# One query-and-choice job per tile and head, three of the last v rows on VectorE, and the final norm inside the last layer's program

**Profiler page.** How to read it: one execution, slowest core, us unless ns; L and a number is a source line. 1 busy time by engine, 2 the same in 40 slices (tenths; PEclk the granted TensorE clock), 3 DMA queues, 4 the chain that set the end, 5 groups by cost and what they waited for, 6 DMA issues and landing times. The chain is left out here.

```text
span 2011.4 us, 18777 instructions
## 1 busy us (share of the span) xinstructions
PE 1654.8 (82%) x5687; PEld 877.0 (44%) x5693; DVE 1335.4 (66%) x3042; ACT 446.8 (22%) x1034; POOL 1028.1 (51%) x1198
## 2 busy tenths in 40 slices
PE   6999986989987777777889898868998777777776
PEld 3887745445432222222358776444444222222222
DVE  4966656988987544444379665488998975444443
ACT  1133321222222211111111322212222231111112
POOL 4000002777777777777440000047777777777772
PEclk9999988999999999999989988989999999999998
DMA  9670307999999999999987503279999999999996
GB/s 363 220 243 1 126 5 247 410 409 404 408 400 407 409 409 410 410 410 410 366 313 267 184 1 126 81 271 410 408 406 399 407 410 410 409 410 410 409 410 254
DMA packets 210036, 646.72 MB, mean 322 GB/s; under 512 B 19014, under 2 KB 30626, under 8 KB 209954
## 3 DMA queue, kind: packets, MB, share of 16 engines
q0 software_dynamic: 147456, 536.94, 67.3%
q1 hardware_dynamic: 60948, 108.03, 15.1%
q10 hardware_dynamic: 1552, 0.78, 0.1%
HBM read 644.63 MB, written 1.05 MB: 321 GB/s over the span
## 5 line engine op out<-in xcount | busy, mean ns | idle before, releaser
L1784 PE MATMUL pair<-scratch,nsa 128*128 128x512 f32 x2048 | 982.4, 610 | 271.4 <-DMA scratch<-in_peer_v_dram,idx_cur 232.6
L1283 DVE CUSTOM_DVE_ANT_0 scratch<-scratch,pair 128x1024 f32<-128x1024 f32 x512 | 608.5, 1219 | 334.3 <-DMA scratch<-in_peer_u_dram,idx_cur 330.3
L1784 PEld LDWEIGHTS pair<-scratch,nsa 128*128 128x128 f32 x2048 | 357.0, 190 | 888.1 <-ACT nsa L823 467.4
L525 POOL DMA_INDIRECT scratch<-in_peer_u_dram,idx_cur x512 | 490.8, 959 | 180.5 <-issue 132.7
L525 POOL DMA_INDIRECT scratch<-in_peer_v_dram,idx_cur x512 | 482.5, 942 | 166.6 <-issue 118.8
L823 ACT ACTIVATE nsa<-ident,act_w 128x128 f32<-128x128 f32 x512 | 204.8, 401 | 919.6 <-PE pair L1784 892.0
L535 POOL COPY idx_cur<-idx_all 128x8 int32<-128x8 int32 x64 | 12.7, 199 | 583.7 <-DVEq L1264 583.5
L1385 PE MATMUL pair<-hT,wring 128*128 128x256 f32 x640 | 143.3, 386 | 0.4 <-DMA wring<-in_w_in_dram 0.4
L1385 PEld LDWEIGHTS pair<-hT,wring 128*128 128x128 f32 x640 | 124.1, 194 | 19.0 <-issue 1.0
L1733 PE MATMUL pair<-wring,mixT 128*128 128x512 f32 x128 | 56.3, 596 | 5.4 <-DVE mixT L1178 3.7
L1529 PE MATMUL pair<-scratch 128*128 128x128 f32 x448 | 57.8, 288 | 0.0
(11 more groups left out here) (327 smaller groups left out, 1537.5 us busy)
## 6 DMA issues: line engine op xcount, KB each, us to landing
scratch<-in_ada_w_dram SPq DMA_DIRECT2D x32, 1024.0 KB, 13.4
wring<-in_w_in_dram SPq DMA_DIRECT2D x20, 1024.0 KB, 9.9
wring<-in_ada_w_dram SPq DMA_DIRECT2D x16, 1024.0 KB, 8.2
wring<-in_w_out_dram SPq DMA_DIRECT2D x8, 1024.0 KB, 13.9
wring<-in_peer_wq_dram SPq DMA_DIRECT2D x8, 1024.0 KB, 6.4
scratch<-in_peer_u_dram,idx_cur POOLq DMA_INDIRECT x512, 8.9
scratch<-in_peer_v_dram,idx_cur POOLq DMA_INDIRECT x512, 9.7
scratch<-in_peer_wq_dram SPq DMA_DIRECT2D x4, 1024.0 KB, 6.4
```

The lines of the kernel that those rows point to most:

```text
L525: pool.indirect_dma_start(ring[:, k, :], None, table, bass.IndirectOffsetOnAxis(ap=idx_cur[:, at:at + 1], axis=0))\
L1283: dve.tensor_tensor_reduce(out=row, in0=row, in1=h_psum[t][:, :], scale=1.0, scalar=0.0, op0=ALU.mult, op1=ALU.add, accum_out=hid[:, b * G ...
L1784: ins = mm(bank[2 * t + c][:, :], diag[k % 2], v_ring[:, k, c * 512:(c + 1) * 512], start=False, stop=False, skip_group_check=True)
```

**Old kernel.**

| | before |
|---|---|
| median of three runs | 2016.79 us |
| the profiled execution's own time | 2013.16 us |
| its span | 2011.4 us |
| PE busy | 1654.8 us (82%) |
| DVE busy | 1335.4 us (66%) |
| ACT busy | 446.8 us (22%) |
| POOL busy | 1028.1 us (51%) |
| gathers (queue q0) | 147456 packets, 536.94 MB, 67.3% of 16 DMA engines |
| all DMA | 646.72 MB, mean 322 GB/s |

**Reference program.**

```python
def _peer(h, wq, k1, k2, u, v):            # D = 1024, PEER_QDIM = 256, PEER_TOPK = 16, 8 heads
    def chunk(hc):                         # 128 tokens
        q = (hc @ wq).reshape(PEER_CHUNK, PEER_HEADS, PEER_QDIM)
        s1 = jnp.einsum('chd,nd->chn', q[..., :half], k1)
        s2 = jnp.einsum('chd,nd->chn', q[..., half:], k2)
        v1, i1 = lax.top_k(s1, PEER_TOPK)
        v2, i2 = lax.top_k(s2, PEER_TOPK)
        cand = (v1[..., :, None] + v2[..., None, :]).reshape(PEER_CHUNK, PEER_HEADS, PEER_TOPK * PEER_TOPK)
        sc, ci = lax.top_k(cand, PEER_TOPK)
        e = (jnp.take_along_axis(i1, ci // PEER_TOPK, axis=-1) * PEER_KEYS
             + jnp.take_along_axis(i2, ci % PEER_TOPK, axis=-1))
        gw = jax.nn.softmax(sc, axis=-1)
        hid = jnp.einsum('chkd,cd->chk', u[e], hc)
        act = jax.nn.gelu(hid, approximate=False) * gw
        return jnp.einsum('chk,chkd->cd', act, v[e])
    return lax.map(chunk, h.reshape(-1, PEER_CHUNK, D)).reshape(B, T, D)

    for l in range(DEPTH):
        ...
        x = x + g1 * (mix @ w_out[l])
        h2 = _rmsnorm(x, norm2_g[l]) * (1.0 + sc2) + sh2
        x = x + g2 * _peer(h2, peer_wq[l], peer_k1[l], peer_k2[l], peer_u[l], peer_v[l])
    return _rmsnorm(x, final_g)
```

**Change tried.**

- The queries, scores and choices are 16 jobs, one per tile and head (`JOBS`: tile, head, the group behind which it is chosen), each with 128-token queries; the choices of both tiles are spread to group 23.
- The first job's query and scores are issued on TensorE ahead of the last output product (tile 1, second half), and its `choose` on VectorE ahead of that product's addition and of tile 1's normalisation.
- The first head pair's query weights lie in the other half of the scratch buffer and are loaded later; the first 8 u gathers no longer wait for the second query, and the first 8 v gathers wait for tile 1's first two queries and follow all u gathers of group 1.
- In the last group of each layer VectorE multiplies and adds the first three v row sets itself; TensorE does five.
- The final norm is part of the last layer's block. Tile 0's is done amid tile 1's gathers, tile 1's at the end; the last barrier and the separate block are gone.
- PSUM banks are assigned anew, and 26 of the 32 groups are unrolled (16 on TensorE before).

```diff
--- before.py
+++ after.py
@@ -45,7 +45,7 @@
...
-EARLY_PLACES = [2, 3, *EARLY, CH_PEER]
+EARLY_PLACES = [2, 3, *EARLY, None, CH_PEER]
 RING_CHUNKS = [i for i in range(len(CHUNKS)) if i != SPARE and i not in EARLY_PLACES]
...
+SUM_BANK = (0, 6)
+JOBS = [(0, 0, -1), (0, 1, -1), (0, 2, 1), (0, 3, 3), (0, 4, 5), (1, 0, 6), (0, 5, 7), (0, 6, 9), (1, 1, 10),
+        (0, 7, 11), (1, 2, 13), (1, 3, 15), (1, 4, 17), (1, 5, 19), (1, 6, 21), (1, 7, 23)]
+EARLY_QUERIES = [(1, 0), (1, 1)]
+ROLLING = [n for n, (t, h, _) in enumerate(JOBS) if (t, h) not in EARLY_QUERIES]
+ONE_BANK, LATE_QUERIES = 9, 11
+UNROLLED = 26
+DVE_ROWS = 3
+def jobs_behind(g):
+    return [n for n, (_, _, at) in enumerate(JOBS) if at == g]
 class Steps:
@@ -153,7 +168,7 @@
         act_w = sb("act_w", 2 * GROUP)
         pair = [ctx.enter_context(nc.psum_tensor(f"pair{i}", [P, 1024], F32)) for i in range(4)]
         bank = [pair[i // 2][:, (i % 2) * 512:(i % 2 + 1) * 512] for i in range(8)]
-        h_psum = [pair[3], pair[2]]
+        h_psum = [pair[3], pair[1]]
         x3 = cut(x_sb, 0, T, D)
...
@@ -406,7 +439,7 @@
                             n = EARLY_PLACES.index(i)
                             if i == CH_PEER:
-                                sp.wait_ge(z_ready, 1)
+                                sp.wait_ge(y_psum, 1)
                             elif n >= 4:
...
-                        if i == CH_OUT:
-                            load_chunk(CH_PEER)
...
                         if i == CH_PEER - 1:
+                            load_chunk(CH_PEER)
...
+                    if l == DEPTH - 1:
+                        sp.wait_ge(gain_used, 2)
+                        sp.dma_start(gain[:, :], a["final_g"].rearrange("(a d) -> a d", a=1).to_broadcast([P, D]))\
+                          .then_inc(final_in, 16)
+                        for t in range(T):
+                            sp.wait_ge(out_ready, t + 1)
+                            sp.dma_start(out[0, t * P:(t + 1) * P, :], tok3[:, t, :]).then_inc(out_done, 16)
+                        sp.wait_ge(out_done, 16 * T)
...
-                        sp.wait_ge(streamed, B_PEER + PEER_HEADS)
+                        sp.wait_ge(keys_scored, len(JOBS))
...
                     for g in range(NG):
                         pool.wait_ge(idx_ready, g + 1)
                         for k in range(GROUP):
-                            if g == 0 and k == 4:
-                                pool.wait_ge(streamed, B_PEER + 2)
                             gather(u_rows, u_ring, u_landed, u_used, g, k)
-                            if k == GROUP - 1 and g < NG - 1:
-                                copy_indices(g + 1)
-                            if g:
+                            if g == 0 and k == GROUP - 2:
+                                copy_indices(1)
+                            if g > 1:
+                                if k == GROUP - 1 and g < NG - 1:
+                                    copy_indices(g + 1)
                                 gather(v_rows, v_ring, v_landed, v_used, g - 1, k)
+                        if g == 1:
+                            pool.wait_ge(q1_psum, 2)
+                            for k in range(GROUP):
+                                if k == GROUP - 1:
+                                    copy_indices(2)
+                                gather(v_rows, v_ring, v_landed, v_used, 0, k)
...
+                    query_copy(0)
+                    h_copy(0)
+                    query_copy(1)
                     act.wait_ge(x_added, 4)
                     squares(1, 1)
                     root(1, 1)
-                    q_psum = [bank[2 + i][:, :].rearrange("p (i s) -> p i s", i=2) for i in range(2)]
-                    act.wait_ge(q0_psum, 1)
-                    act.activation(peer_q[0][:, :, 0:P], q_psum[0][:, :, 0:P], ACT.Copy).then_inc(q0_ready, 1)
...
+                    exponentials(0)
+                    query_copy(2)
+                    hT_copies(1, 1, (0, 1))
+                    for i in range(2):
+                        act.wait_ge(q1_psum, i + 1)
+                        act.activation(peer_q[2 + i], bank[2 + i][:, 0:256].rearrange("p (i s) -> p i s", i=2),
+                                       ACT.Copy).then_inc(q1_ready, 1)
+                    exponentials(1)
...
+                    def final_squares(t):
+                        act.wait_ge(final_x, t + 1)
+                        act.activation(tok3[:, t, :], x3[:, t, :], ACT.Square,
+                                       accum_out=stat[:, 74 + t:75 + t]).then_inc(final_ssq, 1)
+                    def final_sqrt(t):
+                        act.wait_ge(final_inv, t + 1)
+                        act.activation(stat[:, 80 + t:81 + t], stat[:, 78 + t:79 + t], ACT.Sqrt).then_inc(final_root, 1)
+                    for g in range(UNROLLED):
+                        experts(g, g % 2, [n for n in jobs_behind(g + 2) if n in ROLLING])
+                        if g == TG + 2 and l == DEPTH - 1:
+                            final_squares(0)
+                        elif g == TG + 6 and l == DEPTH - 1:
+                            final_sqrt(0)
+                        if g == TG - 4:
                             h_copy(1)
-                        experts(2 * h + 1, 1)
-                        if h < PEER_HEADS - 3:
-                            query_copy(h + 3)
-                    with act.Fori(TG // 2, NG // 2) as i:
+                        for n in jobs_behind(g):
+                            exponentials(n)
+                    with act.Fori(UNROLLED // 2, NG // 2 - 1) as i:
                         for b in range(2):
                             experts(2 * i + b, b)
+                    experts(NG - 2, 0)
+                    gelu(NG - 1, 1)
+                    act.wait_ge(act_ready, NG)
+                    for k in range(DVE_ROWS, GROUP):
+                        act.wait_ge(v_used, GROUP * (NG - 1) + RING + max(k - DVE_ROWS - 1, 0))
+                        act.activation(diag[k % 2], ident[:, :], ACT.Copy,
+                                       scale=act_w[:, GROUP + k:GROUP + k + 1]).then_inc(diag_ready, 1)
+                    if l == DEPTH - 1:
+                        final_squares(1)
+                        final_sqrt(1)
                 @block.vector
...
+                    for n in range(B_OUT, B_OUT + 3):
+                        add_out(n)
...
+                    def normalise(n):
+                        t, h, _ = JOBS[n]
+                        at = (t * PEER_HEADS + h) * TOPK
+                        w, total = wexp[:, at:at + TOPK], stat[:, 72:73]
+                        dve.wait_ge(wexp_exp, n + 1)
+                        s.then(dve.tensor_reduce(total, w, AXX, ALU.add))
+                        s.then(dve.reciprocal(total, total))
+                        s.then(ts(w, w, total, None, ALU.mult))
...
+                        ins = tt(x3[:, t, :], x3[:, t, :], yg, ALU.add)
+                        if l == DEPTH - 1:
+                            ins.then_inc(final_x, 1)
+                        else:
+                            s.then(ins)
+                    def final_root_mean(t):
+                        dve.wait_ge(final_ssq, t + 1)
+                        s.then(ts(stat[:, 76 + t:77 + t], stat[:, 74 + t:75 + t], 1.0 / D, RMS_EPS, ALU.mult, ALU.add))
+                        dve.reciprocal(stat[:, 78 + t:79 + t], stat[:, 76 + t:77 + t]).then_inc(final_inv, 1)
+                    def final_norm(t):
+                        dve.wait_ge(final_root, t + 1)
+                        dve.wait_ge(final_in, 16)
+                        stt(out=tok3[:, t, :], in0=x3[:, t, :], scalar=stat[:, 80 + t:81 + t], in1=gain[:, :],
+                            op0=ALU.mult, op1=ALU.mult).then_inc(out_ready, 1)
...
                     dve.sem_inc(u_used, RING)
-                    choose(0, 0)
-                    normalise(1, slice(0, 1))
-                    for h in range(PEER_HEADS):
-                        if h < PEER_HEADS - 1:
-                            choose(0, h + 1)
-                        experts(2 * h, 0, 0)
-                        choose(1, h)
-                        if h == PEER_HEADS - 1:
-                            dve.sem_inc(choice_ready, TG)
-                        experts(2 * h + 1, 1, 0)
-                        if h < PEER_HEADS - 1:
-                            normalise(h + 2, slice(h + 1, h + 2))
-                        else:
-                            normalise(h + 2, slice(PEER_HEADS, 2 * PEER_HEADS))
+                    choose(0)
+                    add_out(B_OUT + 3)
+                    normalise(0)
+                    choose(1)
+                    for g in range(UNROLLED):
+                        dots(g, g % 2, g // TG)
+                        for n in jobs_behind(g - 1):
+                            if n > 0:
+                                normalise(n)
+                        if g == 1:
+                            choose(2)
```

(156 more changed lines are left out.)

151 lines of the change are left out of this document (45 added, 106 removed).

**Predicted.** The gather was taken to set the time, its 16 DMA engines busy throughout at 408 to 410 GB/s. Savings of 18 + 3 + 5.2 + 3 + 3.7 = 33 us off 2016.8 gave 1984 us, range 1974 to 1997.

**After the run.** Change in run time: -0.65%.

The changed kernel takes 2000.9 us (median of nine runs, 1994.7 to 2010.8); the kernel before, run beside it, 2015.0 us (nine runs, 2006.6 to 2020.9). The ratio is 0.9935, 95% interval 0.9912 to 0.9958: faster by 0.65%, about 14 us.

The account below looks back on a forecast made before the run.

Parts of the forecast that it names:

- Start of the first dots: Layer 1's ramp: query and choose moved ahead of tile 1's last output product start the dots 9 us earlier.
- Its walk along VectorE: Layer 1: scores near 1300, choose near 1310, then tile 1's addition and normalisation (about 6 us), second choose, dots near 1326.
- The ramp's worth at the end of the gather: Gather: 9 us per layer from earlier dots (18), plus 1.5 per layer from choices spread over 24 groups (3).
- The hole in the DMA: DMA's idle share just ahead of the first dots (share 0.23) should largely vanish; no size of its own.
- The tail: After the last dot: three of nine 1.74 us rows moved to VectorE save 5.2 us in the last layer, 3 in layer 0.
- The final norm: After x complete: separate block's start (1.5), tile 0's square (1.0) and scaling (1.2) leave the 10.9 us path: 3.7 us.
- The strongest way to the other side: Amid the gather: new gather order and unrolled code lose 0.8 us in each of 52 groups, 42 us; slower had 0.02.

Follow-up runs that it names:

- four profiled kernels: Changed kernel, 2000.9 us; with first job after last output product, 2003.57; that plus tile 1's queries before second job's, 2011.67; changed with half query weights of heads 4-7, 2000.12.
- the three of the old kind: Kernel before, 2015.0 us; it with half the query weight rows of heads 4 to 7 left out, 2014.34 us; it with the moved loading alone, 2015.0 us.
- a fifth changed kernel: Changed kernel with no rows on VectorE, TensorE doing all eight v rows of the last group: 2004.57 us, one run.

**Why the prediction was wrong.**

**The main cause of what was measured.** The kernel became 14 us faster because the dots with u start 9 us sooner in each layer, and the gather ends 6.9 and 6.2 us sooner with them (694.5 and 695.0 to 687.6 and 688.8 us, counted from the addition of tile 0's second output half), and because the final norm gives 3.9 us and the tail, from the last dot to the finished y, 2.0; some 4 to 5 us of this went with a lower clock. The main part of the 9 us is that VectorE no longer waits about 6 us between its first two choices for an exponential, which stood behind a 7.07 us query of both tiles: 5.8 and 5.6 us (layers 0 and 1). Another 1.9 us lie ahead of the first choice's indices, where VectorE no longer waits for tile 1's transposes (1.2 us) and copies them (0.69 us), and 1.2 and 1.5 us come from the early first job. Two runs show that the order and size of TensorE's and ScalarE's work ahead of the first dots sets this: with the first job put back behind the last output product the first dot came only 1.2 and 1.5 us later and the kernel took 2003.6 us; with tile 1's transposes and queries also put ahead of the second job's query, it came another 4.6 and 4.3 us later, the last dot 3.4 and 4.1 us later, and the kernel took 2011.7 us. What is left between that and the kernel before, 3.1 us at the first dot, was read from the traces and not isolated.

**Start of the first dots: right by its size, not by its reason.** The prediction put the first dot 9 us earlier, and it was 8.9 and 9.0. Its walk along VectorE came true too: on the kernel before's time scale it had the scores near 1300, the first choice done near 1310 and the first dot near 1326, and counted from tile 0's addition they came at 1299.9, 1309.4 and 1325.9. But it gave the gain to the first job's place ahead of the last output product. That place brings the first indices 7 us forward, and then tile 1's addition and normalisation fill the time before the second choice. The prediction had itself written down that VectorE "then adds the last output part and normalises tile 1", and missed that the kernel before idled 6.1 us at the same place, between its first two choices.

**The ramp's worth at the end of the gather: mis-sized.** Booked were 9 us per layer and 1.5 us more from choices spread over more groups, 21 us in all; measured were 13.1 us. This is the step that failed most: it took every microsecond won at the first dot to be won at the last, and then added some. From the first dot to the last it takes 2.0 and 2.9 us more than before, not 1.5 us less. In layer 1 the kernel before lost DMA rate in one place (403 and 401 GB/s from 1500 to 1600 us), and the changed one loses it in another (397 GB/s from 1750 to 1800 us), where the last choices of tile 1 now are: the bubbles moved. The rest of the 2 to 3 us was not isolated. It is not the moved load of weights and the earlier first u gathers (alone in the kernel before they left the last dot at 694.6 and 694.7 us). It is not the query weights, which now meet the first u gathers: with 2 MB of them left out the engines idled at 113 GB/s behind the first dot and the last dot came 0.3 and 0.1 us later.

**The hole in the DMA: it vanished as forecast, and that was worth nothing.** The prediction set the idle DMA just ahead of the first dots (busy share 0.23) beside its 9 us, as what should largely vanish. The window that it read begins 0.14 us behind the first dot; the same stretch has a share of 1.02 now. Filling it is worth nothing, as the run just named shows: a ring slot is free only when a dot has used it, so the first dot sets the clock for the gather, full engines or not.

**The tail: mis-sized, 8.2 us booked, 2.0 measured.** The prediction took TensorE's 1.74 us per row off three times. The rows have to land first: TensorE now idles 3.1 us until the fourth lands, 5.2 us after the last dot. With all eight rows on TensorE the stage from the last dot to y took 16.5 us, with three on VectorE 13.9 us in layer 1 and 15.5 us in layer 0: 2.6 and 1.0 us. The rest of the change took 0.8 us per layer of it back (16.5 against 15.7 us before), since ScalarE makes the last group's first weight matrix later than it did. In layer 0 the granted clock fell during the stage, after TensorE's pause, and five rows took 10.52 us in place of 8.82. The window of that stage in the changed kernel, and the same of layer 1 (us, then busy us of PE, PEld, DVE, ACT, POOL, the granted clock, DMA share, GB/s):

```profile
985.00:1004.00 19.00, 14.43 (x29) 5.76 (x29) 7.78 (x11) 2.13 (x7) 2.67 (x3) 0.91 0.70 248
```

```profile
1975.00:1994.00 19.00, 14.61 (x33) 5.85 (x33) 8.40 (x10) 2.51 (x7) 3.51 (x4) 1.00 0.57 216
```

The Trainium skill, in "TensorE: Matmul & The Clock Gate", section "HAM oscillation — how this bites in real kernels", warns that idle gaps of TensorE amid a kernel bring its clock down. Layer 0 agrees (0.91 mean, after the pause of 3.06 us); layer 1 had a pause of 3.08 us and stayed at 1.00, so a pause of this length may or may not cost it. Of the eight such tails in four profiled kernels five had a stretch at the low clock, and of the eight tails in kernels whose last rows are all on TensorE none did.

**The final norm: right.** 3.7 us were booked, 3.9 measured (10.93 to 7.06 us from x complete to the end).

**The clock, in the mixer above all: left out.** All terms of the sum together measured 18.8 us without the mixer, and the medians differ by 14. The mean granted clock of the whole span was 0.967 in twenty runs of the kernel before and 0.9636 in nine of the changed one. A line through the runs gives 2015.5 us for the kernel before and 1996.9 us for the changed one at a clock of 0.967: 18.6 us apart, close to the 18.8 us of the stages. So about 4 to 5 us of the gain went with a lower clock. In the profiles most of it lies in the mixer, where the change computes nothing new: both mixers together had 92 to 116 us at the low clock in the four kernels with three rows on VectorE, 82 to 92 us in the three of the old kind; both tails together had 3 to 10 us against none. Kernels of the changed kind had the lower mean clock (0.963 to 0.965 in 34 runs of four kernels, against 0.967 to 0.968 in 59 runs of three; a fifth changed kernel, run once, had 0.967), so chance is a poor explanation; the moved weight load is ruled out (2015.0 us and 0.967 with it alone). What in the change brings it to the mixer stays open.

The strongest way to the other side, 42 us given back amid the gather by unrolled code and the new order of gathers, did not come: the DMA ran at 409 GB/s through most of it, and 4.9 us were lost in both layers.

**What to carry to other kernels.**

Where a gather runs through rings, find what starts the first consumer and trace that chain back through every engine's program order: a small operation that waits behind a big one for another tile sets the end hundreds of us later, and idle DMA beside it is only a symptom. Before booking work taken off an engine at the end of a stream, compare the engine's pace with the pace at which its last inputs land; only the difference, and what was backed up, can be won. Cut two profiles at common events and compare untouched stages first, so that a clock's variation is not read as part of the change.

**What the runs showed of the hardware that was not expected.**

- The token mixer, untouched, took from 573.4 to 587.3 us (both layers together) in the eight profiles, with 82 to 116 us of it at the low clock. Per 0.001 of mean granted clock the time of the changed kernel and of the kernel before moved by 1.4 and 1.6 us, and the runs of one kernel spread over 16 to 20 us with it.
- TensorE paused for 3.06 us in one layer's tail and for 3.08 us in the other's, and only the first was followed by a lower clock (five rows in 10.52 and 8.82 us). Over four profiled kernels, pauses of 3.06 to 3.08 us in eight tails came with a lower clock in five, and the tails took 13.8 to 16.9 us.
- The same 32 matmuls of a query took 3.73 us at the full clock and 5.24 us at a mean of 0.72.
